# The last layer's fourth modulation vector made inside its input projection, its weights through one slot

## What was changed

The vector m[3] of the last layer is computed in three new steps H of the input projection: H0 and H1 are the matmuls and row copies of the halves, H2 the transposes and the reduction. Both halves of its weights go through slot 6, one after the other, ahead of the output projection's weights. They no longer use slot 5, whose load waited for the attention's 48th unit. In the ring of the last layer's experts slots 1 and 6 change places, and the sixth vector's first half goes to slot 1 instead of 6.

```diff
--- before.py
+++ after.py
@@ -288,7 +288,7 @@
         def colchunk(key, w, n0, n1, slots):
             cyc(key, w[:, n0:n1].rearrange("(c p) n -> p c n", p=128), (w.shape[0] // 128, n1 - n0), slots)
 
-        two, eight, ten = [0, 1], [1, 2, 3, 0, 6, 9, 4, 5], [4, 2, 0, 1, 3, 11, 9, 6, 5, 10]
+        two, eight, ten = [0, 1], [1, 2, 3, 0, 6, 9, 4, 5], [4, 2, 6, 0, 3, 11, 9, 1, 5, 10]
 
         def ada_loads(l, js, slots, hs=(0, 1)):
             w = T["w_ada"][0] if l < 0 else T["w_ada_2"][l]
@@ -301,7 +301,7 @@
                 if (nm, l, e, h) == ("up", 0, 0, 1):
                     ada_loads(0, [5], [4, 5])
                 if (nm, l, e, h) == ("gate", 1, 1, 0):
-                    ada_loads(1, [5], [6, 5])
+                    ada_loads(1, [5], [1, 5])
                 src = T[f"w_exp_{nm}_2"][l, e, h * 512:h * 512 + 512, :]
                 if (nm, l) == ("down", 0):
                     src = src.rearrange("(s p c) n -> p s (c n)", s=2, c=2)
@@ -341,10 +341,9 @@
         ada_loads(1, [2], [4, 5])
         add(("kvup",), T["w_kv_up_2"][0], (1, 2048), 0)
         add(("qup",), T["w_q_up_2"][0].rearrange("(c p) n -> p c n", p=128), (2, 1536), 1)
-        ada_loads(1, [3], [6, 5], (0,))
+        ada_loads(1, [3], [6])
         for i in range(2):
             colchunk(("outo", i), T["w_out_odd_2"][0], i * 512, i * 512 + 512, two)
-        ada_loads(1, [3], [6, 5], (1,))
         ada_loads(1, [4], [3, 7])
         expert_loads(1)
 
@@ -2890,15 +2889,17 @@
 
         def dve_moe(l):
             tag = f"m{l}"
-            for h in range(2):
-                dve_ada_row(l, 3, h)
+            if l == 0:
+                for h in range(2):
+                    dve_ada_row(l, 3, h)
 
             def fourth():
                 for h in range(2):
                     dve_ada_row(l, 4, h)
 
             dve_norm(tag, fourth)
-            dve_ada_end(l, 3)
+            if l == 0:
+                dve_ada_end(l, 3)
             dve_ada_end(l, 4)
             dve_hT(tag)
             dve_topk(l)
@@ -2906,10 +2907,11 @@
             dve_experts1() if l else dve_experts0()
 
         def pe_moe(l):
-            for j, b0 in ((3, 6), (4, 4)):
+            for j, b0 in ((4, 4),) if l else ((3, 6), (4, 4)):
                 for h in range(2):
                     pe_ada_mm(l, j, h, b0 + h)
-            pe_ada_end(l, 3, 6, 7)
+            if l == 0:
+                pe_ada_end(l, 3, 6, 7)
             pe_ada_end(l, 4, 0, 1)
             pe_route(l)
             pe_topk(l)
@@ -3039,8 +3041,8 @@
         ODD = [("P", 0), ("T", 2), ("A", 0), ("B", 0), ("P", 1), ("T", 3), ("A", 1), ("B", 1), ("C", 0), ("G",),
                ("P", 2), ("T", 4), ("A", 2), ("B", 2), ("C", 1), ("U", 0),
                ("P", 3), ("T", 5), ("A", 3), ("B", 3), ("C", 2), ("U", 1), ("U", 2),
-               ("P", 4), ("A", 4), ("U", 3), ("B", 4), ("P", 5), ("A", 5), ("C", 3), ("U", 4), ("B", 5), ("U", 5),
-               ("C", 4), ("U", 6), ("U", 7), ("C", 5)] + [("U", i) for i in range(8, 15)]
+               ("P", 4), ("H", 0), ("A", 4), ("U", 3), ("B", 4), ("P", 5), ("H", 1), ("A", 5), ("C", 3), ("U", 4), ("B", 5), ("U", 5),
+               ("C", 4), ("U", 6), ("U", 7), ("H", 2), ("C", 5)] + [("U", i) for i in range(8, 15)]
 
         def pe_odd():
             pe_ada_mm(1, 0, 0, 7)
@@ -3078,6 +3080,8 @@
                     m.then_inc(*K.full("cT", j))
                 elif kind == "G":
                     pe_ada_end(1, 2, 7, 6)
+                elif kind == "H":
+                    pe_ada_end(1, 3, 4, 5) if a[0] == 2 else pe_ada_mm(1, 3, a[0], 4 + a[0])
                 elif kind == "U":
                     pe_up(0, a[0])
 
@@ -3156,6 +3160,8 @@
                             .then_inc(*V.read("cT", j))
                 elif kind == "G":
                     dve_ada_end(1, 2)
+                elif kind == "H":
+                    dve_ada_end(1, 3) if a[0] == 2 else dve_ada_row(1, 3, a[0])
                 elif kind == "U":
                     dve_up(0, a[0])
 
@@ -3574,10 +3580,6 @@
                     for j in (4, 5):
                         Q.wait_ge("full", "xT", j, 1)
                     Q.wait_ge("sqx", 5)
-                if key == ("ada", 1, 3, 1):
-                    Q.wait_ge("full", "pv", "o", 47)
-                    Q.wait_ge("upk", 3, 5)
-                    Q.wait_ge("upU", 3, 9)
                 if key == ("ada", 1, 4, 0):
                     Q.wait_ge("full", "pv", "o", 63)
                 if slot == 11 and not no:
```

## What the kernel has to compute

```python
m = (silu(c) @ w_ada[i] + b_ada[i]).reshape(bsz, 1, 6, 1024)
h_lat = modulate(rmsnorm(x, norm_mix[i]), m[:, :, 0], m[:, :, 1])     # 512 tokens, and 256 of context
y_lat, _ = odd_mixer(h_lat, h_ctx, ...)     # input projection, q and kv up, attention, output projection
x = x + m[:, :, 2] * y_lat
h_lat = modulate(rmsnorm(x, norm_ffn[i]), m[:, :, 3], m[:, :, 4])     # m[3] is the shift, h * (1 + m[4]) + m[3]
x = x + m[:, :, 5] * ec_moe(h_lat, w_router[i], w_gate, w_up, w_down)  # 16 experts, 64 tokens each
```

## The kernel as it stood

| | |
|---|---|
| time, median of 3 (lowest to highest) | 2346.51 us (2345.6 to 2348.09) |
| the profiled execution | 2341.99 us, its span 2340.1 us |
| TensorE busy | 2152.6 us (92%) |
| VectorE busy | 972.2 us (42%) |
| DMA, mean over the span | 234 GB/s |
| granted TensorE clock, mean | 0.978 |
| chain that ended last | PE 74%, DMA 10%, DVE 8%, ACT 3% |

### Its profile

One profiled execution on the slowest core, in us unless ns is written; L12 is line 12 of the kernel. 1 busy time (PEld: TensorE's weight loads), 2 busy tenths in 40 slices (PEclk: granted clock), 3 DMA queues, 4 the chain that ended last, 5 costly groups with the idle time before them and its releaser, 6 DMA issues.

```text
span 2340.1 us, 34962 instructions
## 1 busy us (share of the span) xinstructions
PE 2152.6 (92%) x14482; PEld 1246.3 (53%) x14482; DVE 972.2 (42%) x2397; ACT 609.1 (26%) x1293; POOL 252.3 (11%) x541
## 2 busy tenths in 40 slices
PE   5999999999788979999999998889999899998897
PEld 3896548996576943444444443556665333333332
DVE  4466656677875352122222213756662411111111
ACT  3244435335555230000000001455551200000000
POOL 0000000001233210000000000322321000000000
PEclk9999999999999999999999999989999999999999
DMA  8225711103000489999999989100034699999998
GB/s 282 91 73 180 249 44 55 55 19 126 1 1 2 146 333 393 393 395 403 392 389 401 396 341 339 57 1 1 1 109 166 255 420 421 421 420 420 420 420 336
DMA packets 109530, 547.89 MB, mean 234 GB/s; under 512 B 8095, under 2 KB 35503, under 8 KB 80446
## 3 DMA queue, kind: packets, MB, share of 16 engines
q1 hardware_dynamic: 102238, 523.12, 56.1%
q0 software_dynamic: 4864, 16.78, 3.2%
q10 hardware_dynamic: 2272, 5.77, 0.7%
HBM read 524.67 MB, written 20.97 MB: 233 GB/s over the span
## 4 chain that ended last, share of the span: by engine, by line
PE 74%; DMA 10%; DVE 8%; ACT 3%; issue 2%; SPq 2%; POOL 1%; DVEq 0%; ACTq 0%; POOLq 0%
PE PS L2612 14%; PE PS L2775 9%; PE PS L2625 7%; DMA AR<-in_w_exp_gate_dram 6%; PE PS L859 6%; PE PS L878 3%; PE PS L1080 3%; PE PS L1152 2%; DMA AR<-in_w_ada_dram 2%; PE PS L2738 2%; PE PS L1992 2%; PE PS L1994 2%; PE PS L1993 2%; DMA AR<-in_w_exp_down_dram 2%; PE PS L478 1%
## 5 line engine op out<-in xcount | busy, mean ns | idle before, releaser
L2775 PE MATMUL PS<-AR 128*64 128x512 f32 x1536 | 348.0, 602 | 31.2 <-DMA AR<-in_w_exp_gate_dram 18.9
L2612 PE MATMUL PS<-AR 128*64 128x512 f32 x1536 | 343.3, 599 | 3.0 <-DVE AR L2684 2.0
L2775 PEld LDWEIGHTS PS<-AR 128*64 128x64 f32 x1536 | 109.5, 138 | 242.8 <-issue 216.7
L2612 PEld LDWEIGHTS PS<-AR 128*64 128x64 f32 x1536 | 106.7, 137 | 215.0 <-issue 214.9
L859 PE MATMUL PS<-AR 96*128 96x512 f32 (+3 forms) x480 | 181.0, 493 | 3.6 <-POOL AR L836 1.9
L966 DVE TENSOR_REDUCE AR<-PS 128x1 f32<-128x768 f32 (+1 forms) x160 | 135.7, 849 | 100.4 <-PE PS L859 81.7
L2625 PE MATMUL PS<-AR 128*32 128x256 f32 x3072 | 175.7, 380 | 0.0
L921 ACT ACTIVATE AR<-PS,AR 128x768 f32<-128x768 f32 (+1 forms) x160 | 130.5, 816 | 52.6 <-DVE AR L971 24.6
L2625 PEld LDWEIGHTS PS<-AR 128*32 128x32 f32 x3072 | 94.9, 110 | 76.2 <-issue 15.4
L878 PE MATMUL PS<-AR 128*128 128x128 f32 x800 | 117.2, 276 | 15.3 <-DVE AR L1139 8.4
L859 PEld LDWEIGHTS PS<-AR 96*128 96x128 f32 (+1 forms) x480 | 81.8, 194 | 78.0 <-issue 75.4
(11 more groups left out here) (445 smaller groups left out, 3739.9 us busy)
## 6 DMA issues: line engine op xcount, KB each, us to landing
AR<-in_w_exp_gate_dram SPq DMA_DIRECT2D x64, 2048.0 KB, 18.4
AR<-in_w_exp_up_dram SPq DMA_DIRECT2D x64, 2048.0 KB, 18.6
AR<-in_w_exp_down_dram SPq DMA_DIRECT2D x63, 2048.0 KB, 17.8
AR<-in_w_ada_dram SPq DMA_DIRECT2D x30, 2048.0 KB, 11.9
AR<-in_w_in_dram SPq DMA_DIRECT2D x12, 1024.0 KB, 5.1
AR<-in_w_in_even_dram SPq DMA_DIRECT2D x9, 1024.0 KB, 5.3
AR<-in_w_out_dram SPq DMA_DIRECT2D x2, 2048.0 KB, 10.4
AR<-in_w_out_even_dram SPq DMA_DIRECT2D x4, 1024.0 KB, 13.3
```

The lines of the kernel that those rows point to most:

```text
L2612: t = pe.matmul(bank(b)[64 * q_:64 * q_ + 64, :], op, w[:, c, 512 * q_:512 * q_ + 512], start=(h == 0 and c == 0), stop=(h == 1 and c == 3 ...
L2775: m = pe.matmul(bank(b)[64 * q_:64 * q_ + 64, :], op, w[:, c, 512 * q_:512 * q_ + 512], start=(h == 0 and c == 0), stop=(h == 1 and c == 3 ...
```

## Forecast, written ahead of the run

The prediction took the input projection as bound by a chain of short in-order steps and the last layer's experts by weight loads. It summed 2346.5 + 11 - 5 = 2352.5 us, with 2344 to 2360 in 8 of 10 cases.

## Timing with the edit

Change in run time: +0.51%.

| | before | with the change |
|---|---|---|
| time, median | 2346.19 us (6 runs, 2342.09 to 2348.34) | 2358.39 us (6 runs, 2355.03 to 2362.14) |
| ratio, 95% interval | | 1.0051 [1.0038, 1.0065] |
| the profiled execution, its span | 2341.99, 2340.1 us | 2355.03, 2353.4 us |
| TensorE busy | 2152.6 us | 2162.4 us |
| VectorE busy | 972.2 us | 972.3 us |

The kernel became slower by 12.2 us. VectorE's busy time is the same. TensorE does the same matmuls in 9.8 us more, at a lower mean clock; 4.4 us of that lie ahead of the last transpose step (1380.3 us busy before, 1384.7 with the change), where the diff touches nothing and the time grew by only 1.9 us.

The account below looks back on a forecast made before the run.

Parts of the forecast that it names:

- the added steps would make the attention start about 11 us later: Last layer's input projection: waits for both weight halves, rows, closing transposes and reductions put the attention about 11 us later.
- The landing: Input projection: each half of the weights, loaded through slot 6, takes 9.1 us to land while TensorE stands still.
- The second half's matmuls: Input projection: sixteen matmuls take 7.08 / 4 = 1.8 us, ending at 1511.6 after the second half lands at 1509.8.
- The latent transposes: Input projection: the transposes that ran at 1497.73 before the change come 13.9 us late.
- VectorE's lag behind TensorE: Input projection: VectorE answered the transposes of 1497.73 only at 1501.92, so 3 to 4 us of the delay are absorbed.
- the load-bound tail would be 5.0 us shorter: Last layer's experts: the saturated load stream loses one transfer of 2.1 MB, 5.0 us at 421 GB/s.
- The sum: Whole kernel: 2346.5 + 11 - 5 = 2352.5 us.
- The forecast of a slower kernel: Whole kernel: slower by over 0.2%, chance 0.63.
- The way to no loss: Weights land sooner than 9.1 us, VectorE's chain hides most of both stalls (+2), experts start 6 earlier: 2342.5 us.

## Looking back

### Why the kernel became slower, and where the prediction was right and wrong

The main cause: TensorE, working in order, waits inside the input projection for two loads of 2 MB that follow one another through one slot. The first can be issued only behind the step in which the last tile's transposes are made, the second only when the first half's matmuls are done, and each takes 7.8 us to land. From that transpose step to the attention it took 37.3 us before and 48.2 us with the change. These 10.8 us are most of the 12.2 by which the median rose. With the three new steps alone moved further down the list, behind the landings, that stretch took 36.6 us and the kernel 2344.07 us, 14.3 us less than with the change. The same work was then free. The new steps were also meant to take one transfer out of the load-bound tail; that tail became no shorter (490.0 us before, 489.8 with the change), so nothing stood against the loss.

- **That the added steps would make the attention start about 11 us later: right** (10.8). The terms in it were off and evened out. The landing was taken as 9.1 us and measured 7.8, twice. The second half's matmuls were put at 1.8 us and took 3.64: their mean granted clock was 0.50 (the 1.2 GHz level), after TensorE had stood idle for 4.26 us. The same 16 matmuls took 1.92 us with the steps late, at a clock of 1.00. The latent transposes were forecast 13.9 us late and came 15.4 us late, or 13.5 less the 1.9 that the execution was late anyway.
- **That VectorE's lag behind TensorE would absorb 3 to 4 us of it: right.** VectorE took up the latent transposes 4.2 us behind them before and 0.9 us with the change, so 3.3 us went into that gap. Of those 13.5 us, 10.8 reached the attention, with the added transposes and reductions in them.
- **That the load-bound tail would be 5.0 us shorter, for one transfer less in it: wrong.** This is the step that failed. The prediction took the DMA share of 0.94 to 1.01 from the output projection to the end as a sign that a transfer taken out of that stream is time saved. The load did move out, and the DMA engines spent the time idle: 5.4 us of transfer are missing in two dips of their rate, around 1897 and 1911 us. From the end of the output projection to the landing of the last load it took 490.0 us before, 489.8 with the change, and 489.6 with the new steps but the old order of the experts' slots. The queue of loads ran only a few microseconds ahead there: before, a load issued between 1876 and 1916 us had landed 9.2 to 11.7 us later (medians for the three kinds of weights), of which its own 2.1 MB take 5.0 at 421 GB/s. That leaves an estimated lead of 4 to 7 us, against the 5.0 that were taken out. Slots come free when the first experts' matmuls are done, and the experts did not start sooner: 44.1 us behind the output projection before, 45.0 with the change. Half of TensorE's 7.08 us of modulation matmuls was gone, but the normalization of the tokens held it up: behind its 3.64 us it stood 3.25 us idle.
- That it is the slots was shown by starting the experts sooner. With half of the top-k rounds left out of the changed kernel, they started 3.8 us sooner, the last load landed 3.7 us sooner (486.1 us), and the time fell by 4.4 us to 2353.97, with 2.2 us of transfer missing in the dips instead of 5.4. In the kernel before, the same cut started the experts 2.8 us sooner and changed neither the last landing (490.2 us) nor the time (2346.74 us).
- **The sum** was 2352.5 us, +6 over before. The measured +12.2 (interval 8.9 to 15.3) is close to this +11 without the -5. The forecast of a slower kernel held for the reason given. That the range of 2344 to 2360 us held the time, near its upper end, is owed to its width: one of the two terms was missing altogether. The way to no loss that was named had the weights land sooner, VectorE hide most of both waits, and the experts start 6 us earlier. The weights did land sooner, but VectorE's own list has the row copies in the same places, so it waited as well, 3.58 and 6.76 us for TensorE's two groups of matmuls, and the experts started no earlier.

What stays open: why the kernel with the steps late lies 2.3 us under the kernel before (0.9987 [0.9976, 0.9997]). The stretch up to the attention is 0.7 us shorter in its profiled execution, and what makes it so is not shown. The 0.9 us that the attention took longer with the change are not explained either; without the new steps it took 255.1 us in one execution and 256.6 in another, so they may be no effect at all. Nor is it shown why the weights' first half took 9.1 us to land before and 7.8 with the change.

### What to carry to other kernels

When work is moved into a stretch that every engine does in a fixed order, place each step by the landing of its operand, and not only by where it fits in the list: a load through a slot that is reused serializes landing, use, issue and landing again, and two steps placed some ten microseconds too early cost 11 us where the same steps later cost none. In this kernel a DMA share of 1.0 over a long window did not tell how much backlog the queue of loads had. Before counting a transfer taken out of a saturated stream as time, compare how far the loads' issue runs ahead of their data with what is taken out; if the lead is smaller, the next limit is the pace at which slots come free, and the gain needs both.

### What the runs showed of the hardware

The same sixteen modulation matmuls took 1.92 us at a mean granted clock of 1.00 and 3.64 us at 0.50 (the levels are 2.4 and 1.2 GHz). The slow ones came after TensorE had stood idle for 4.26 us; the first half's, after 3.37 us, still ran at 1.00. The Trainium skill, "TensorE: Matmul & The Clock Gate", section "What's actually happening", says that the throttled state is the default and that activity releases it; the clock of 0.50 behind the longer wait agrees.

With the new steps late, spread between the short steps where nothing waits for a load, the mean granted clock was 1.00 from the last transposes to the attention and 1.00 in the 19 us after it. Without the new steps it was 0.83 and 0.79 in one execution, 0.92 and 0.88 in another; with the new steps where the change has them, 0.85 and 0.83. The attention's first score matmuls show it: eleven in 6.31 us before, eight in 2.82 us with the steps late. Only one execution with the steps late was profiled, so how much of the difference is theirs is not shown. Nor did the clock set the length of the stretch before: it took 37.3 us at 0.83 and at 0.92.

A load of 2 MB on idle DMA engines took 7.8 us from its issue to the matmuls that waited for it, twice over. With the steps late, where nothing waited, the same two loads took 7.9 us (median) from issue to landing. In two executions without the new steps the first half's load took 9.1 and 9.2 us; the cause is open. The Trainium skill, "SBUF — State Buffer", section "The DMA setup-cost knee", has a fixed part of about 2 us beside bytes over 436 GB/s, which makes an estimate of 6.8 us for 2.1 MB; the measured 7.8 us are 1.0 us above it.
